# Moving the transposes of the second block's input tiles one gating group later each

**Profile.** One profiled execution on the slowest core, in us unless ns is written; L12 is line 12 of the kernel. 1 busy time (PEld: TensorE's weight loads), 2 busy tenths in 40 slices (PEclk: granted clock), 3 DMA queues, 4 the chain that ended last, 5 costly groups with the idle time before them and its releaser, 6 DMA issues.

```text
span 342.7 us, 5627 instructions; the slowest of 8 cores (340.1 to 342.7 us)
## 1 busy us (share of the span) xinstructions
PE 292.4 (85%) x1792; PEld 152.2 (44%) x1792; DVE 187.3 (55%) x350; ACT 122.0 (36%) x215; POOL 110.5 (32%) x161
## 2 busy tenths in 40 slices
PE   0326549997899999999999999999999999999840
PEld 0213224443444445444455454446555557765410
DVE  0321016355553554737778836468853666667982
ACT  2611024118442234723445262443415244232320
POOL 7292244223323531412226342121432112222210
PEclk9999859999899999999999999999999999999995
DMA  5999999999999994193132816211180102527223
GB/s 163 211 149 178 159 160 163 166 192 261 211 197 168 148 155 106 32 249 122 62 82 103 182 66 148 61 63 62 63 221 25 33 0 105 142 69 196 89 111 122
DMA packets 14156, 44.50 MB, mean 130 GB/s; under 512 B 1968, under 2 KB 2352, under 8 KB 13104
## 3 DMA queue, kind: packets, MB, share of 16 engines
q0 software_dynamic: 6624, 21.24, 34.6%
q1 hardware_dynamic: 7504, 22.91, 24.2%
HBM read 51.02 MB, written 8.85 MB: 175 GB/s over the span
## 4 chain that ended last, share of the span: by engine, by line
PE 63%; DMA 23%; DVE 5%; issue 3%; POOL 2%; ACT 1%; DVEq 1%; POOLq 0%; ACTq 0%
PE pb L477 38%; PE pb L704 14%; DMA xa<-x_p 12%; DMA wada<-wada_l 11%; PE pb L592 7%; PE pb L403 1%; PE pb L656 1%; DVE ob L802 1%; PE pb L814 1%; POOL xa L314 1%; ACT junk L378 1%; DVE xn L389 1%; DVE ob L720 1%; DVE ob L721 1%; POOL wh L352 0%
## 5 line engine op out<-in xcount | busy, mean ns | idle before, releaser
L477 PE MATMUL pb<-hT,win_bf 128*128 128x512 bf16 (+3 forms) x680 | 127.4, 344 | 0.0
L477 PEld LDWEIGHTS pb<-hT,win_bf 128*128 128x128 bf16 x680 | 66.5, 98 | 56.1 <-issue 2.0
L704 PE MATMUL pb<-wout_bf,yT 128*128 128x512 bf16 (+1 forms) x256 | 58.1, 379 | 2.0 <-POOL yT L676 1.2
L477 PE MATMUL pb<-hT,wh 128*128 128x512 bf16 (+3 forms) x280 | 54.9, 357 | 2.8 <-DVE hT L423 2.8
L676 POOL TENSOR_TENSOR yT<-tmp,tmp 128x512 bf16<-128x512 f32 (+3 forms) x20 | 22.0, 1099 | 68.6 <-DVE tmp L666 39.2
L551 POOL TENSOR_TENSOR yT<-tmp,tmp 128x512 bf16<-128x512 f32 (+3 forms) x20 | 23.7, 1187 | 59.1 <-DVE tmp L546 41.0
L733 ACT ACTIVATE junk<-ob 128x1024 bf16<-128x1024 f32 (+1 forms) x16 | 16.9, 1057 | 72.3 <-DVE ob L723 59.9
L477 PEld LDWEIGHTS pb<-hT,wh 128*128 128x128 bf16 x280 | 27.9, 100 | 27.9 <-issue 8.1
L532 DVE SCALAR_TENSOR_TENSOR tmp<-spad,pv,tmp 128x512 f32<-128x512 f32 (+2 forms) x40 | 26.7, 667 | 20.4 <-ACT tmp L525 13.1
L704 PEld LDWEIGHTS pb<-wout_bf,yT 128*128 128x128 bf16 (+1 forms) x256 | 24.0, 99 | 29.6 <-issue 2.7
L592 PE MATMUL pb<-wv_bf,hT 128*128 128x512 bf16 (+1 forms) x136 | 30.3, 379 | 0.0
(11 more groups left out here) (88 smaller groups left out, 261.7 us busy)
## 6 DMA issues: line engine op xcount, KB each, us to landing
y_p<-ob SPq DMA_DIRECT2D x15, 512.0 KB, 2.7
xc<-x_p SPq DMA_DIRECT2D x14, 512.0 KB, 7.7
wada<-wada_l POOLq DMA_DIRECT2D x6, 1024.0 KB, 34.6
xa<-x_p POOLq DMA_DIRECT2D x10, 512.0 KB, 40.1
win_bf<-win_l POOLq DMA_DIRECT2D x17, 256.0 KB, 43.2
xa<-x_p SPq DMA_DIRECT2D x8, 512.0 KB, 6.8
wout_bf<-wout_l POOLq DMA_DIRECT2D x2, 1024.0 KB, 60.6
wh<-winh_l POOLq DMA_DIRECT2D x4, 256.0 KB, 26.7
```

Of the source, the lines that this page charges most:

```text
L477: ii = pe.matmul(bk.t[:, 0:B.N], lhsT=wsl(m, k), rhs=hT[B.h][:, k, 0:B.N], start=(k == 0), stop=(k == 7))
L704: ii = pe.matmul(bk.t[R, :], lhsT=yT[B.y][:, k, ti * 128:ti * 128 + P], rhs=wout_bf[:, n, k, :], start=(k == 0), stop=(k == 7))
```

**Starting point.**

- time, median of 3 (lowest to highest): 345.98 us (345.92 to 346.61)
- time of the profiled execution: 344.56 us
- its span, slowest of 8 cores: 342.7 us (the cores: 340.1 to 342.7)
- busy: TensorE / VectorE / ScalarE / GpSimd: 85% / 55% / 36% / 32%
- TensorE busy from 82.40 to 93.50 us: 7.78 of 11.10 us, mean granted clock 0.85
- TensorE busy from 93.50 to 101.30 us: 7.80 of 7.80 us, clock 1.00
- TensorE busy from 101.30 to 186.50 us: 85.20 of 85.20 us, clock 1.00
- DMA engines' share, 82.40 to 93.50 and 93.50 to 101.30 us: 1.06 and 1.00

**Reference program.**

```python
h = rms_norm(x, g_norm) * (1 + scale) + shift          # scale, shift, gate from c
h_a, b_a, c_a, z_a, u_b, v_b, z_b = split(h @ w_in)    # 7 x 512 columns
s   = c_a * h_a
y_a = b_a * dwconv3(s) * silu(z_a)
v_n = layer_norm(v_b, g_v, b_v)                        # chunks of 128 positions
y_b = u_b * (tril(w_s) @ v_n + b_s) * silu(z_b)
x   = x + gate * (concat(y_a, y_b) @ w_out)
y   = rms_norm(x, g_final)
```

**Modification.** Inside the loop over the four gating groups of a block, what the first block does for the second moves to later groups: the transposes of tiles 0 and 1, and the sums and scalings of tiles 2 and 3, from behind the first group to behind the second; the transposes of tiles 2 and 3 from behind the second to behind the third. The modulation stays behind the third.

```diff
             GB(B, j)
-            if b == 0 and j == 0:
+            if b == 0 and j == 1:
                 nxp(prep2, 0, "act")
                 nxp(prep2, 1, "dve")
                 nxp(prep_sq, 2)
                 nxp(prep_sq, 3)
                 nxp(prep_xn, 2)
                 nxp(prep_xn, 3)
-            if b == 0 and j == 1:
+            if b == 0 and j == 2:
                 nxp(prep2, 2, "act")
                 nxp(prep2, 3, "dve")
-            if b == 0 and j == 2:
                 prep3(NX, range(8), "both")
```

**Predicted.** TensorE was taken to set the end, busy without a gap from 101.3 to 186.5 us. The new order's 2.4 us less 0.6 us for the clock gave 345.98 - 1.8, about 344.2 us, range 343.0 to 346.2 us.

**After the run.** The edit saved 0.56% of the run time.

The changed kernel took 343.48 us (median of 5; 342.91 to 345.06) against 345.92 us (345.12 to 346.61) for the kernel before beside it. The ratio is 0.9944, with a 95% interval of 0.9925 to 0.9963: faster by 0.56%, about 1.9 us (1.3 to 2.6).

A forecast was written before the change was run, and what follows sets the result against it.

The forecast's parts named there:

- the late weights: Second to fourth gating groups, asked for earlier: weights land near 83.8 to 95.4 us, leaving about 2.4 of 4.4 us.
- 0.6 us off for a clock: Second and third groups: the two waits for weights can lower TensorE's clock again, so 0.6 us is taken off.
- 4.4 us of waits: TensorE, 82.6 to 93.4 us: three stops of 1.12, 1.17 and 1.04 us plus a 4.76 us group for 3.62.
- forecast 2.4 us: End of the fourth gating group: 98.8 us in the new order against 101.2 before, with late weights counted.
- the waits and the slow group: Before the second block: three waits for normalised tiles and one group at reduced clock, together some 4.4 us.
- a gain ahead of 101.3 us: TensorE is busy without a gap from 101.3 to 186.5 us, so earlier gains should reach the end nearly whole.
- The strongest way to a slower kernel: Waits for weights leave the clock halved over third and fourth groups, 3.5 us more each, about 350 us; slower 0.10.

**Why the prediction was right.**

The main cause of the gain: ahead of the second block TensorE lost time twice in a row. It waited for tiles 0 and 1, and on four of eight cores the group behind that wait ran at a lowered clock (4.76 to 5.30 us for 3.62); on the four others, and on one of the first four, it then waited 1.0 to 1.3 us for tiles 2 and 3. The lowered clock and the second wait hide each other's removal, and the change removes both, the second wait on six of eight cores. The runs show it in a square of four: with nothing done the ratio is 1; with only the transposes of tiles 2 and 3 moved 1.0010; with only the waits ahead of tiles 0 and 1 filled by unused matmuls, so that the clock stays up in the group behind, 1.0008; with both 0.9956. The change itself gave 0.9944, about 1.9 us. (The second of the four was timed on another chip than the last two, each against the kernel before beside it.)

The length of the first wait itself isn't part of the gain, as far as the runs show: filled with unused matmuls it still stood, and the ratio was 0.9956 all the same; in the change TensorE waited for weights in its place. In the mean of the cores it was 1.9 us for tiles 0 and 1 before, and 1.9 us for weights after. What fell is the rest: 0.7 us for tiles 2 and 3 to 0.2, and 0.7 us of longer group to nothing. This is a core (core 0) of the kernel before whose second group ran at full clock, with the waits for tiles 2 and 3 behind it:

```profile
86.58 3.62 PE L477 MATMUL pb<-hT,win_bf 128*128 128x512 bf16 x16
...
90.71 0.61 PE L403 MATMUL pb<-ident,xn 128*128 128x128 bf16 x8 [0.17 <-DVE xn L389]
92.15 0.61 PE L403 MATMUL pb<-ident,xn 128*128 128x128 bf16 x8 [0.83 <-DVE xn L389]
```

Point by point:

- The prediction said 344.2 us, faster by 1.8 us; measured were 343.48 us and 1.9 us by the ratio. Way and size were right.
- It said that the late weights would give back about 2 of some 4.4 us, with waits of 1.2 us ahead of the second group and about 1.6 us ahead of the third. In the trace after, six cores waited 0.2 to 1.2 us ahead of the second group and two not at all; seven waited 0.6 to 1.9 us ahead of the third; together 1.9 us in the mean. With the changed kernel reading weights that were there already, these waits were gone on every core. In the kernel before, the same made no difference (ratio 1.0014). So the weights became the limit only with the change, as the prediction put it.
- It took 0.6 us off for a clock that the new waits could lower. That did not happen: the granted clock from 82 to 95 us was 1.00 on all eight cores. The step was mis-sized by all of its 0.6 us.
- It took its 4.4 us of waits from the profiled core, which of all eight had lost the most: there the distance from the first group's mixing product to the second block was 19.04 us, in the mean 17.57. On that core the sum of tile 2 had waited 2.50 us for the transfer of its x tile, which is why its last transpose came so late. Against the forecast 2.4 us, the mean of that distance fell by 1.28 us (to 16.29). This was the other mis-sized term. It and the clock term err in opposite directions, so that the sum came so near is in part luck. The second block began 1.7 us earlier in the mean, 0.4 us more than that, because the first group was done that much earlier in that execution, which the change doesn't touch.
- It added the waits and the slow group as if each were worth its length. They aren't: on the cores where the second group ran at full clock, the transposes of tiles 2 and 3 waited instead, and the distance was 17.06 us on three of these four and 17.39 on one, little less than the 17.5 to 17.9 on three of the four with the slow group. For the whole change the sum is still about right, as both go.
- It said that a gain ahead of 101.3 us reaches the end nearly whole. From the second block's start to the end it took 240.9 us before and 241.1 us after.
- The strongest way to a slower kernel, groups at a lowered clock behind new waits, did not come about here, but a near variant shows that it is real. With the first pair moved and the second pair's transposes directly behind it, TensorE waited 4.31 us for tile 2, the third group took up to 6.17 us where 3.62 is usual, and the kernel was slower by 1.29%. The waits for tiles were the larger part of it, 4.8 us in the mean of the cores, and the lowered clock 1.5 us. In the change the third group's matmuls stand in that place and cover most of the chain of copy, sum and scaling; where the weights were there already, 1.35 us of waiting for tiles 2 and 3 were left on every core.

Of the clock, the rows show that a group of 16 matmuls takes 3.62 us at a granted 1.00, which is the upper of the two levels (2.4 GHz), and 4.2 to 6.2 us where it fell to the lower (1.2 GHz) for part of the group (mean granted clock 0.70 over one of 5.14 us, 0.58 over one of 6.17); each time TensorE had waited and done only short transposes before. The Trainium skill, in "TensorE: Matmul & The Clock Gate", section "What's actually happening", names these two states and says that activity releases the throttle. The runs with the transposes of tiles 2 and 3 moved agree: with unused matmuls in the first waits the second group took 3.62 us on all eight cores, without them 5.14 to 5.30 on three. Over all executions timed, a core's mean granted clock was 0.964 or less in 24 of 80 cases without the unused matmuls and in 1 of 72 with them; in the changed kernel it was so in 1 of 40.

**What to carry to other kernels.**

Waits that stand one behind the other before the same deadline aren't worth their sum: take away each alone, and both together, before giving either the credit. On several cores the time is the slowest core's, so a move whose gain some cores lose again to a lowered clock can show nothing; look at every core's timeline, and at the group behind a wait as well as at the wait. When independent work is put ahead of a wait, look up when that work's own inputs land, and let it cover a whole chain on the other engines, not only its last step.

**What was not expected of the hardware.**

Two waits of 1.12 and 0.67 us with a transpose of 0.45 us between them were followed by a lowered clock on some cores and not on others of the same execution (three of eight with only the transposes of tiles 2 and 3 moved, at the same waits within a hundredth), so one core's trace doesn't tell whether a group will be slow. A single wait of 1.91 us ahead of the third group, behind the second group and two transposes, was followed by a group of 3.61 us in the changed kernel.
